# A decoder layer on eight cores: weight loads held behind shifted copies, a copy moved ahead of exponentials, and the last statistics taken between additions

## The edit

Three edits. In GpSimd's program the loads of the next convolution weights move from the end of chunk c (group 2) to group 0 of the next chunk, behind a wait for the shifted copies of the chunk before; the loads of output weights move too and get such waits. In ScalarE's attention iteration the copies of the turned probabilities and of the turned output come before the exponentials of the next task. In the last block of FFN2 `tile_stats` is split in two parts, which VectorE does for tile t - 1 after the first and the second addition of tile t; the two passes of the normalisation follow one addition later than before.

```diff
--- before.py
+++ after.py
@@ -681,8 +681,6 @@
                 ex.by(e.activation(sv[:, 16:20], sv[:, 12:16], AF.Exp), ("sink", t))
 
             def attn_iter(it):
-                if 0 <= it + 2 < NB:
-                    softmax(it + 2)
                 if 0 <= it + 1 < NB:
                     t = it + 1
                     ACT.wait_ge(mm, ("pT", t))
@@ -695,6 +693,8 @@
                     ACT.wait_ge(mm, ("aT", t))
                     aT_ok.by(e.activation(M[:, 2 * b:2 * b + 2, (i - 1) * 128:i * 128],
                                           bankb[3][:, 0:256].rearrange("p (c t) -> p c t", c=2), AF.Copy), t)
+                if 0 <= it + 2 < NB:
+                    softmax(it + 2)
 
             def conv_out(c, h):
                 b = at_bank[("taps", c, h)]
@@ -808,6 +808,10 @@
                                                ALU.mult, ALU.add, accum_out=acc_out), (F.f, fb, q, t))
 
             def tile_stats(f, t, after):
+                tile_sums(f, t, after)
+                tile_rstd(f, t)
+
+            def tile_sums(f, t, after):
 
                 DVE.wait_ge(*after)
                 DVE.wait_ge(square, (f, t, 3))
@@ -817,6 +821,9 @@
                 small.by(e.tensor_scalar(st[:, t, 14:15], st[:, t, 8:9], -1.0 / D, None, ALU.mult), (f, t, "neg"))
                 DVE.wait_ge(small, (f, t, "neg"))
                 small.by(e.tensor_tensor(st[:, t, 10:11], st[:, t, 10:11], st[:, t, 9:10], ALU.add), (f, t, "var"))
+
+            def tile_rstd(f, t):
+
                 DVE.wait_ge(root, (f, t))
                 small.by(e.reciprocal(st[:, t, 12:13], st[:, t, 11:12]), (f, t, "rstd"))
                 DVE.wait_ge(small, (f, t, "rstd"))
@@ -1094,10 +1101,13 @@
                 for q in range(4):
                     add_down(FFN2, 3, q, t)
                     if t > 1 and q == 0:
+                        tile_sums(3, t - 1, (down, (2, 3, 3, t - 1)))
+                    if t > 1 and q == 1:
+                        tile_rstd(3, t - 1)
                         last_mean(t - 1, D)
-                    if t > 1 and q == 1:
+                    if t > 1 and q == 2:
                         last_root(t - 1, D)
-                tile_stats(3, t, (down, (2, 3, 3, t)))
+            tile_stats(3, 8, (down, (2, 3, 3, 8)))
             last_mean(8, YS)
             last_root(8, YS)
 
@@ -1190,17 +1200,22 @@
                     POOL.wait_ge(th_ok, (c, g))
                     sg_ok.by(e.tensor_scalar(sg_t[u % 2][:], sg_t[u % 2][:], 0.5, 0.5, ALU.mult, ALU.add), (c, g))
                     u += 1
-                    if g == 2 and c <= 5:
-                        load(("cg", c + 2)); load(("ca", c + 2))
-                    if (c, g) == (4, 0):
+                    if g == 0 and 1 <= c <= 6:
+                        POOL.wait_ge(h4_in[(c - 1) % 2], (c - 1, 1))
+                        load(("cg", c + 1)); load(("ca", c + 1))
+                    if (c, g) == (3, 1):
                         POOL.wait_ge(res_v, (1, 4, 1))
                         load_out(0); load_out(1)
-                    if (c, g) == (7, 1):
-                        POOL.wait_ge(mm, ("o", NB - 1))
+                    if (c, g) == (7, 0):
+                        POOL.wait_ge(ex, ("p", NB - 1))
+                        POOL.wait_ge(h4_in[0], (6, 0))
                         load_out(2); load_out(3)
+            POOL.wait_ge(mm, ("o", NB - 1))
+            POOL.wait_ge(h4_in[0], (6, 1))
+            load_out(4)
             conv_square(6, 1)
             POOL.wait_ge(h4_in[1], (7, 1))
-            load_out(4); load_out(5)
+            load_out(5)
             conv_square(7, 1)
             load(("out", 6)); load(("out", 7))
             POOL.wait_ge(mm, ("ca", 7, 2))
```

## What the kernel has to compute

```python
x = layer_norm(DEEPNORM_ALPHA * x + 0.5 * swiglu_ffn(x, ffn1...), ln1_g, ln1_b)
u = x @ w_in + b_in
q, k, v, conv_in = jnp.split(u, split_points, axis=-1)
attn_out = sliding_window_attention_with_sinks(q, k, v, attn_sinks)   # window 128, 16 query heads, 2 kv heads
conv_out = conformer_conv_group(conv_in, conv_dw_w, ...)   # a * sigmoid(gate), causal depthwise conv of 31 taps,
                                                           # layer_norm over channels, silu
mixed = jnp.concatenate([attn_out, conv_out], axis=-1) @ w_out + b_out
x = layer_norm(DEEPNORM_ALPHA * x + mixed, ln2_g, ln2_b)
x = layer_norm(DEEPNORM_ALPHA * x + 0.5 * swiglu_ffn(x, ffn2...), ln3_g, ln3_b)
```

## The kernel as it stood

| what | value |
|---|---|
| time, median of 3 runs (lowest to highest) | 2472.81 us (2472.68 to 2624.83) |
| the profiled execution's own time | 2471.95 us |
| span of its slowest core (all cores) | 2470.9 us (2464.2 to 2470.9) |
| mean granted TensorE clock of the cores | 0.983 to 0.985 |
| TensorE busy, matmuls | 2346.4 us (95%) |
| VectorE busy | 711.1 us (29%) |
| ScalarE busy | 417.1 us (17%) |
| GpSimd busy | 181.4 us (7%) |
| chain that ended last | TensorE 82%, DMA 6%, VectorE 4%, ScalarE 4% |

### Its profile

The page is one execution under the profiler, slowest core; times in us unless marked ns, Lnnn a source line. Parts: engine busy times, 40 slices in busy tenths (PEclk is TensorE's granted clock), DMA queues, the critical chain, the costliest instruction groups (busy, mean ns, idle before and its releaser), DMA issues.

```text
span 2470.9 us, 33277 instructions; the slowest of 8 cores (2464.2 to 2470.9 us)
## 1 busy us (share of the span) xinstructions
PE 2346.4 (95%) x13113; PEld 1207.2 (49%) x13256; DVE 711.1 (29%) x1358; ACT 417.1 (17%) x1033; POOL 181.4 (7%) x311
## 2 busy tenths in 40 slices
PE   6999999999999999989787799999999999999996
PEld 3665466545654565444444345444444444444442
DVE  0111211121112111677664347342200221121137
ACT  0000000000000001536454327000000000000022
POOL 2000000000000000000021210100000001000000
PEclk9999999999999999999998899999999999999998
DMA  9984047414742276053344390764066317524622
GB/s 141 181 161 82 13 75 115 69 24 67 114 69 34 44 109 105 1 145 64 63 89 92 78 199 7 145 114 101 10 112 112 58 18 130 94 41 68 116 62 113
DMA packets 51129, 212.15 MB, mean 86 GB/s; under 512 B 5792, under 2 KB 8864, under 8 KB 42912
## 3 DMA queue, kind: packets, MB, share of 16 engines
q0 software_dynamic: 38448, 165.30, 41.3%
q1 hardware_dynamic: 12528, 44.70, 5.7%
HBM read 360.51 MB, written 14.75 MB: 152 GB/s over the span
## 4 chain that ended last, share of the span: by engine, by line
PE 82%; DMA 6%; DVE 4%; ACT 4%; issue 3%; POOL 1%; SPq 0%; DVEq 0%; ACTq 0%; POOLq 0%
PE ps L336 51%; PE ps L352 21%; PE ps L548 4%; DMA scr<-hch 3%; DMA H<-scr 2%; PE ps L419 1%; DMA xb<-xT 1%; ACT junk L628 1%; PE ps L505 1%; PE ps L514 1%; ACT xb L637 1%; ACT e L679 1%; DVE r L1085 1%; DVE stt L918 1%; DVE r L807 1%
## 5 line engine op out<-in xcount | busy, mean ns | idle before, releaser
L336 PE MATMUL ps<-xb,wring 128*128 128x384 bf16 x4096 | 666.3, 326 | 0.9 <-ACT sil L619 0.9
L336 PE MATMUL ps<-M,wring 128*128 128x512 bf16 x2759 | 605.6, 379 | 3.0
L336 PEld LDWEIGHTS ps<-xb,wring 128*128 128x128 bf16 x4096 | 400.7, 98 | 266.2 <-issue 1.2
L352 PE MATMUL ps<-dring,hT 128*128 128x512 bf16 x2265 | 497.0, 379 | 2.5
L790 DVE TENSOR_TENSOR hT<-sil,ps 128x384 bf16<-128x384 f32 (+1 forms) x220 | 133.6, 608 | 1135.4 <-PE ps L336 1096.9
L336 PEld LDWEIGHTS ps<-M,wring 128*128 128x128 bf16 x2816 | 275.4, 98 | 331.8
L619 ACT ACTIVATE sil<-ps 128x384 f32<-128x384 f32 (+1 forms) x220 | 117.1, 533 | 1642.6 <-PE ps L336 1642.5
L352 PEld LDWEIGHTS ps<-dring,hT 128*128 128x128 bf16 x2312 | 226.2, 98 | 272.5
L807 DVE SCALAR_TENSOR_TENSOR r<-ps,r 128x512 f32<-128x512 f32 x272 | 186.1, 690 | 371.7 <-PE ps L352 370.5
L352 PE MATMUL ps<-dlast,hT 128*128 128x512 bf16 x664 | 146.6, 379 | 0.8
L514 PE MATMUL ps<-xb,wring 128*128 128x352 bf16 x768 | 122.7, 319 | 0.0
(11 more groups left out here) (123 smaller groups left out, 1058.8 us busy)
## 6 DMA issues: line engine op xcount, KB each, us to landing
wring<-w1g POOLq DMA_DIRECT2D x44, 512.0 KB, 6.4
wring<-w1u POOLq DMA_DIRECT2D x44, 512.0 KB, 7.6
wring<-w2g POOLq DMA_DIRECT2D x44, 512.0 KB, 6.6
wring<-w2u POOLq DMA_DIRECT2D x44, 512.0 KB, 6.8
wring<-win POOLq DMA_DIRECT2D x26, 512.0 KB, 7.2
dring<-w1d POOLq DMA_DIRECT2D x8, 1408.0 KB, 17.1
dring<-w2d POOLq DMA_DIRECT2D x8, 1408.0 KB, 16.0
r<-xr SPq DMA_DIRECT2D x9, 1024.0 KB, 10.3
```

The costliest lines, as they stand in the source:

```text
L336: i = e.matmul(bank[b][:, 0:n], w[:, k, :], xsrc[F.f][:, k, t0:t0 + n], start=(k == 0), stop=(k == KC - 1))
L352: i = e.matmul(bank[b][:, :], hT[F.f][:, c, col:col + 128], w[:, c, :], start=(c == 0), stop=(c == nb - 1))
```

## Expected

TensorE's own work was taken to bound the kernel, except in the mixer and at the end. Savings of 31 + 11 + 8 + 9 = 59 us, taken as 56, gave 2417 us, range 2401 to 2440.

## On the chip

The edit saved 2.2% of the run time.

The kernel after takes 2417.63 us (median of 4 runs) against 2472.74 us for the kernel before, ratio 0.9778 with a 95% interval of 0.9755 to 0.98. The profiled execution has a span of 2416.5 us on its slowest core and granted clocks of 0.993 to 0.994, where before had 0.983 to 0.985. Medians are over all runs, also those in which one die ran at a lower clock and took longer (one of the four here for each kernel); ratios leave such runs out.

The account below looks back on a forecast made before the run.

Parts of the forecast that it names:

- the terms for the copies and the clock: Mixer: 31 us from TensorE's wait for the shifted copies, plus 11 us from half-pace work after long waits.
- The copies came late because the stores ahead of them were issued just after two weight loads: Mixer: stores keep SyncE waiting 7.2 us on average; nearly all of the taps' 35.1 us wait goes, 31 us.
- Held until the copies have landed: GpSimd's weight loads wait for the shifted copies to land, so nearly all of the taps' wait should go: 31 us.
- Loads that start 16 us before the next store and 19 us before their use: Held weight loads start about 16 us before the next store, with some 19 us left before their use.
- The clock, 11 us after four or five long waits: Taps and attention matmuls run at half pace after long waits; about 2.5 us for each wait, 11 us.
- The copy of turned probabilities, 8 us net of 15.9: Attention: with the copy first, TensorE waits only for the exponentials' end; VectorE's pace takes some back, 8 us net.
- Terms that simply add up: Whole kernel: savings of 31, 11, 8 and 9 us sum to 59 us; 56 us taken for possible waits on VectorE.
- The end, 9 us: Last block: statistics between additions cost about 1.4 us instead of 3.3; VectorE's lag falls to 2 or 3 us.
- The way to slower, GpSimd's waits hold back the gates and the weights arrive late: Mixer: six chunks at 12 us would give back 72 us, ending near 2488 us; slower by over 2%: chance 0.02.

## Afterwards

### Why the prediction was right, and which of its terms were off

The forecast was 2417 us, within 2401 to 2440; measured were 2417.63 us, 55 us less than 2472.74. The main cause of the gain is that weight loads, above all those of the next convolution weights, no longer start just ahead of the store of a chunk's gated product, whose data TensorE's taps of the convolution wait for in shifted copies. With the loads of convolution and output weights moved and nothing else, the kernel went from 2473.5 to 2448.16 us, and TensorE's wait for the shifted copies went from 35.1 to 3.3 us. The rest is ScalarE's order (copies out of PSUM before the next exponentials), 14 us alone (2459.4 us), and the statistics of the last block taken between additions, 9 us alone (2464.41 us). The total agrees with the forecast more closely than its terms do, and in that there is luck: the moved loads gave 25 us where the terms for the copies and the clock had 42, ScalarE's order gave 14 us where 8 was put, and the remaining 7 us of the 55 came only from making the changes together.

- **The copies came late because the stores ahead of them were issued just after two weight loads: right.** In the kernel before, such a store took 9 to 11 us until its copies could be issued. With twelve of these loads left out it took 2.6 to 4.6 us, and the wait for the copies was 8.4 us instead of 35.1, all of it behind one store that followed two loads of output weights. In the longest wait, 10.8 us, the copies themselves were slow as well: issued 3.0 us after two loads of output weights, they landed after 9.7 us (median of the four), where those of the other whole chunks took 4.3 to 4.8 us. By the Trainium skill, page "DMA: Bandwidth & Descriptors", section "Issuing engines are not separate DMA queues", transfers started by SyncE and by GpSimd end up on the same 16 DMA engines and interleave; the run without the loads is in line with this, 2.6 to 4.6 us against 9.2 to 11.2 us. The forecast of 31 us from this wait was close: it fell by 27.2 us in the whole change, less 2.6 us of new waits for weights.
- **"Held until the copies have landed" as the reason: only the place mattered.** With the convolution weights no longer held, but still issued one group of the projections later, the kernel took 2415.4 us, the same as with the hold (2417.63), and TensorE waited 3.7 us for the copies instead of 7.9.
- **Loads that start 16 us before the next store and 19 us before their use: too generous.** With the hold they were issued 4.0 to 17.1 us before the next store, and those of the first five chunks 10.6 to 16.1 us before TensorE used them. The last pair, 4.0 us ahead of a store, was issued only 4.5 us before TensorE was ready for it. That is where the 2.6 us of waits for weights come from; the stores' waits are longer, too (36.9 us against 26.2 without the hold).
- **The clock, 11 us after four or five long waits: the total right, its owner half right.** After a wait of 10.8 us the taps took 3.60 us instead of 1.91, at a granted clock of 0.50, the lower of the two levels (1.2 GHz). The Trainium skill, page "TensorE: Matmul & The Clock Gate", Part 1, says that an idle array falls to 1.2 GHz and busy work releases it; the trace agrees, 3.60 us behind the long wait and 1.91 us for taps that follow work without a wait. The whole change gave 10.6 us back in the stretch of the convolution, from its first projections to the first output matmul that waits for its normalisation (busy time of TensorE 199.91 to 189.31 us, granted clock 0.90 to 0.96). With the loads alone moved the taps did recover, 38.6 to 31.8 us of busy time in the mean of the eight cores. But the waits in the attention chain had grown by 6 us, and the projections behind them took 126.0 us instead of 123.2, so that only 4.2 us came back in all (199.7 to 195.5 us) and the clock of the slowest core rose only to 0.92. The 10.6 us came only when both kinds of wait were cut.
- **The copy of turned probabilities, 8 us net of 15.9: too small.** It was argued that TensorE would wait only for the exponentials, and that VectorE's pace would take part back. The first half is right: 15.9 us became 4.5 us with the order alone. The second half failed. ScalarE also computes the gate's tangent after this work, and now does it earlier; VectorE's waits for the sigmoid fell from 40.1 to 13.3 us, and where TensorE waits for VectorE two neighbouring scores stand 8.04 us apart instead of 9.22. The order alone gained 14 us. That the earlier tangent is the cause is read from the trace and was not tested by itself.
- **Terms that simply add up: they don't.** In that stretch, in the mean of the eight cores, the moved loads alone save 23.7 us (255.8 to 232.1), the order alone 10.3 us (to 245.5), both 41.9 us (to 213.9), with the statistics playing no part there. The missing 7.9 us are 3.4 us of TensorE's busy time (199.7 us before, 195.5 and 196.5 us with one of the two, 188.9 us with both) and 4.5 us of waits. Each change alone lengthens the other's wait: with the order alone the wait for the copies rose from 31.9 to 36.6 us, and with the loads alone the waits in the attention chain rose by 6 us.
- **The end, 9 us: right.** VectorE needed about 10.3 us a tile against TensorE's 8.7 and began the last addition 11.8 us after TensorE's last matmul; with the statistics between the additions it is 3.2 us, a little more than the 2 to 3 us forecast. The statistics alone gained 9.1 us.
- **The way to slower, GpSimd's waits hold back the gates and the weights arrive late: seen, but small.** TensorE waited 2.6 us for weights, in the last chunk alone. Without the hold on the convolution weights the stretch of the convolution is 3.4 us shorter in the mean of the cores (210.5 against 213.9 us).

### What to carry to other kernels

When a small transfer on the path is slow, look at what was issued just before it on any queue: moving a large prefetch by one step, while it still has time to land, can take the small transfer off the path at almost no cost (here 0.5 us of waits for weights); a wait to enforce the order may be superfluous. When statistics need a round trip to another engine, put independent work of the same engine between their halves. And before a wait's length is put down as gain, look at the second chain just behind it: here it took back 6 us until it was shortened too.

### What was not expected of the hardware

Loads in flight more than tripled the time of a smaller store. The same store of a whole chunk, 265 KB (timelines of GpSimd and SyncE in the kernel before, in order of time; then SyncE's with the loads only moved; the copies `H<-scr` are issued once the store has landed):

```profile
1280.75 1.15 POOL L1122 DMA_DIRECT2D wring<-win  x2
...
1281.59 0.34 SPq L1248 DMA_DIRECT2D scr<-hch  x1
...
1289.73 1.15 POOL L1126 DMA_DIRECT2D wo_e<-wout  x2
...
1292.75 2.14 SPq L1257 DMA_DIRECT2D H<-scr  x4
```

```profile
1279.78 0.34 SPq L1253 DMA_DIRECT2D scr<-hch  x1
1282.90 1.72 SPq L1262 DMA_DIRECT2D H<-scr  x4
```

It is 11.2 us from store to copies against 3.1 us. The copies that follow the two loads of output weights were slow in turn: they landed 8.7 to 10.5 us after their issue, those of the chunk before them 3.1 to 5.4 us after theirs.

The low clock outlasts the work right behind a long wait. Windows of the kernel before around the 10.8 us wait show 0.50 for the taps, 0.73 for the next 3.2 us and 1.00 after that. The 0.73 is a mixture: the attention matmuls in it still ran slow (1.03 us for the turn of the probabilities instead of 0.62, until about 1310.6), the projections behind them at full pace (4.94 us).

```profile
1305.00:1308.80 3.80, 3.73 (x36) 1.38 (x36) 0.00 (x0) 0.02 (x1) 0.00 (x0) 0.50 0.00 0
1308.80:1312.00 3.20, 3.20 (x32) 2.40 (x29) 2.15 (x4) 1.25 (x2) 1.27 (x1) 0.73 0.03 8
1312.00:1323.00 11.00, 11.00 (x109) 6.79 (x108) 6.99 (x13) 6.13 (x19) 3.97 (x4) 1.00 0.39 66
```

Nor is it bound to long waits. In the kernel with the loads only moved, two short waits with a piece of work between them, in some of the attention iterations, were followed by slow matmuls as well: here the turn of the probabilities took 1.01 us instead of 0.61, and the projections behind it 6.85 us instead of 4.94. After a single wait of 1.46 us, in the same kernel, the turn took its usual 0.61 us (last row).

```profile
1228.58 0.39 PE L456 MATMUL ps<-kT,M 64*128 64x256 bf16 x4 [2.76 <-DVE s L933]
1230.44 1.01 PE L467 MATMUL ps<-idb,e 128*128 128x128 bf16 x8 [1.47 <-ACT pT L691]
...
1231.89 6.85 PE L514 MATMUL ps<-xb,wring 128*128 128x352 bf16 x32
...
1286.70 0.61 PE L467 MATMUL ps<-idb,e 128*128 128x128 bf16 x8 [1.46 <-ACT pT L691]
```
